# Depthwise taps on sixteen 32x32 tiles of TensorE, in halves between the projection's tiles

## The diff under test

TensorE takes 20 taps of each channel tile (24 of the last) on 32x32 tiles, sixteen matmuls to a round. `glu_rot` holds three copies of the frames, with the partitions moved by 32, 64 and 96; six DMAs per channel tile make them. TensorE's taps are cut into two halves of the frames: the first half stands between the two projection tiles of the next unit, the second behind them. VectorE keeps 11 taps (7 of the last tile) and adds eight sums of 288 columns from PSUM instead of two of 576. Behind the last unit the channel means are interleaved with the halves of the taps; the transposes of the newest frames move behind the variance, their copies from ScalarE to VectorE; the split of the second projection's second weight unit moves ahead of the layer norm on ScalarE and into it on VectorE. At the start, the tap weights for the moved copies are loaded by six DMAs instead of two and transposed as 18 rows instead of 7.

```diff
-PE_TAPS = 14
-PAIRS = PE_TAPS // 2
+ROTS = 4
+SET = 6
+PE_TAPS = ROTS * SET
+CROSS = PE_TAPS - SET
...
-            glu_swap = sb(mix, "glu_swap", [P, 2, FW])
-            diag = sb(mix, "diag", [P, 2, PE_TAPS, P // 2])
-            fold = sb(mix, "fold", [P, P // 2])
-            ccn = sb(mix, "ccn", [PAD, 2, D])
+            glu_rot = sb(mix, "glu_rot", [P, 2, ROTS - 1, FW])
+            diag = sb(mix, "diag", [P, 2, PE_TAPS, P // ROTS])
+            fold_2 = sb(mix, "fold_2", [P, P // 2])
+            fold = sb(mix, "fold", [P, P // ROTS])
...
+    ccn = [a[0:PAD].rearrange("p k t -> p (k t)")[:, 0:D] for a in (relu, relu2)]
...
+    def rounds(m):
+        return SET if isinstance(m, int) and m == KT - 1 else SET - 1
+    def pe_taps(m):
+        return [j * SET + n for n in range(rounds(m)) for j in range(ROTS)]
+    def dve_taps(m):
+        return [t for t in range(CONV) if t not in pe_taps(m)]
+    STEPS = CONV - ROTS * (SET - 1) + 2 * ROTS
+    def first_sums(m):
+        return 4 if m == KT - 1 else len(dve_taps(m))
...
         for m in range(KT):
             pool.wait_ge(slot_free[1], m + (tile0(U_PW1) // 2 + 1))
-            pool.wait_ge(taps_done, m + 1)
-            for b in range(2):
-                to, of = slice(b * (P // 2), (b + 1) * (P // 2)), slice((1 - b) * (P // 2), (2 - b) * (P // 2))
-                pool.dma_start(glu_swap[to, m % 2, :], glu[of, m, :]).then_inc(swapped[m % 2], 16)
-        pool.wait_ge(slot_free[0], tile0(U_PW2) // 2)
-        pool.wait_ge(slot_free[1], tile0(U_PW2) // 2)
-        pool.dma_start(cc_prompt[0, 0], ccn[:, 0, :]).then_inc(stored, 16)
-        pool.dma_start(cc_sample[0, 0], ccn[:, 1, :]).then_inc(stored, 16)
+            pool.wait_ge(taps_done, 2 * m + 2)
+            for j in range(1, ROTS):
+                at = P - j * (P // ROTS)
+                pool.dma_start(glu_rot[0:at, m % 2, j - 1, :], glu[P - at:P, m, :]).then_inc(moved[m % 2], 16)
+                pool.dma_start(glu_rot[at:P, m % 2, j - 1, :], glu[0:P - at, m, :]).then_inc(moved[m % 2], 16)
+        pool.wait_ge(edges_out, 2)
+        pool.dma_start(cc_prompt[0, 0], ccn[0]).then_inc(stored, 16)
+        pool.dma_start(cc_sample[0, 0], ccn[1]).then_inc(stored, 16)
...
         def diagonals(i, s):
             m = i * 2 + s
-            act.wait_ge(taps_done, m + 1)
-            for t in range(PE_TAPS):
-                w, at = (w_dw, m * CONV + t) if t < PAIRS else (dw_swap, m * PAIRS + (t - PAIRS))
+            act.wait_ge(taps_done, 2 * m + 2)
+            for t in pe_taps(m):
+                w, at = (w_dw, m * CONV + t) if t < SET else (dw_rot, m * CROSS + (t - SET))
                 ins = act.activation(diag[:, s, t, :], fold[:], ACT.Identity,
                                      scale=w[:].rearrange("p k c -> p (k c)")[:, bass.ds(at, 1)])
             ins.then_inc(diag_ready, 1)
...
-        act.wait_ge(gemm_done, tile0(U_PW2) - 1)
-        act.activation(ccn[:, 0, :], flat(0)[0:PAD, :], ACT.Copy).then_inc(slot_free[0], 1)
-        act.wait_ge(gemm_done, tile0(U_PW2))
-        act.activation(ccn[:, 1, :], flat(1)[0:PAD, :], ACT.Copy).then_inc(slot_free[1], 1)
+        split_hi(U_PW2, 0, 1)
         act.activation(no_use[:], eps[:], ACT.Sqrt)
...
-        phase(U_PW2, 4, squares_of(3, U_PW2, V_FFN + 8))
+        phase(U_PW2, 4, squares_of(3, U_PW2, V_FFN + 8), ahead=True)
...
-        def gated(i, d):
-            s = d % 2
-            pe.wait_ge(w_lo, i * 2 + (U_PW1 + d + 1))
-            for m in range(2):
-                pe.wait_ge(slot_free[m], i * 2 + tile0(U_PW1 + d) // 2)
-                first = isinstance(i, int) and i + d + m == 0
-                tile(s, m, x_h, x_l, (lambda k: pe.wait_ge(xl_ready, X_MIX1 + k + 1)) if first else None)
-        def add_taps(i, d):
-            m, s = i * 2 + d, d % 2
-            pe.wait_ge(diag_ready, m + 1)
-            pe.wait_ge(slot_free[1], m + (tile0(U_PW1) // 2 + 1))
-            pe.wait_ge(swapped[s], (i + d // 2) * 32 + 32)
-            pe.wait_ge(conv_ready, m + 1)
-            x = glu[:, m, :]
-            for t in range(PAIRS):
-                for c in range(2):
-                    for across in range(2):
-                        for r in range(2):
-                            rows, to = (slice(h * (P // 2), (h + 1) * (P // 2)) for h in (r, 1 - r if across else r))
-                            tap = t + PAIRS * across
-                            at = tap + c * CH
-                            src = glu_swap[rows, s, at:at + CH] if across else x[rows, at:at + CH]
-                            ins = pe.matmul(sum_ps(r, CH)[to, c, :], diag[rows, s, tap, :], src,
-                                            start=(t == 0), stop=(t == PAIRS - 1))
+        def taps_half(m, c):
+            s = m % 2
+            if c == 0:
+                pe.wait_ge(diag_ready, m + 1)
+                pe.wait_ge(slot_free[1], m + (tile0(U_PW1) // 2 + 1))
+                pe.wait_ge(moved[s], (m // 2 + 1) * 96)
+                if m:
+                    pe.wait_ge(conv_step, m * STEPS)
+            else:
+                pe.wait_ge(conv_step, m * STEPS + first_sums(m) + ROTS)
+            for n in range(rounds(m)):
+                for j in range(ROTS):
+                    for r in range(ROTS):
+                        rows, to = (slice(h * (P // ROTS), (h + 1) * (P // ROTS)) for h in (r, (r + j) % ROTS))
+                        tap = j * SET + n
+                        at = tap + c * CH
+                        src = glu_rot[rows, s, j - 1, at:at + CH] if j else glu[rows, m, at:at + CH]
+                        ins = pe.matmul(ps[to, 4 + r, 0:CH], diag[rows, s, tap, :], src, start=(n == 0),
+                                        stop=(n == rounds(m) - 1))
             ins.then_inc(taps_done, 1)
+        def gated(m, between, behind):
+            pe.wait_ge(w_lo, U_PW1 + m + 1)
+            for n in range(2):
+                pe.wait_ge(slot_free[n], tile0(U_PW1 + m) // 2)
+                tile(m % 2, n, x_h, x_l)
+                (between, behind)[n]()
...
-        gated(0, 0)
-        gated(0, 1)
-        add_taps(0, 0)
-        gated(0, 2)
-        add_taps(0, 1)
-        for i in range(1, KT // 2 - 1):
-            for s in range(2):
-                gated(i, s + 1)
-                add_taps(i, s)
-        gated(KT // 2 - 1, 1)
-        add_taps(KT // 2 - 1, 0)
-        for n in range(2):
-            pe.wait_ge(slot_free[n], tile0(U_PW2) // 2 - 1)
-        for n in range(2):
-            at = SEQ if n == 0 else SEQ + PAD + DEC
-            for k in range(KT):
-                ins = pe.transpose(flat(n)[0:PAD, k * P:(k + 1) * P], glu[:, k, at:at + PAD], ident[:])
-            ins.then_inc(gemm_done, 1)
+        together(U_PW1, 0, x_h, x_l, lambda k: pe.wait_ge(xl_ready, X_MIX1 + k + 1))
+        for m in range(1, KT):
+            gated(m, lambda: taps_half(m - 1, 0), lambda: taps_half(m - 1, 1))
         pe.wait_ge(slot_free[0], tile0(U_PW2) // 2)
-        for k in range(KT - 2):
+        for k in range(4):
             add_mean(k)
-        add_taps(KT // 2 - 1, 1)
-        add_mean(KT - 2)
+        taps_half(KT - 1, 0)
+        for k in range(4, KT - 1):
+            add_mean(k)
+        taps_half(KT - 1, 1)
+        add_mean(KT - 1)
         pe.wait_ge(slot_free[1], tile0(U_PW2) // 2)
-        add_mean(KT - 1)
         for j in range(2 * KT):
             c, k = j // KT, j % KT
             if j == 0:
@@ -1395,7 +1404,13 @@
             pe.wait_ge(cv_sq, j + 1)
             pe.matmul(sum_ps(1, CH)[:, c, :], mean_d[:], cv_sq_of(j), start=(k == 0), stop=(k == KT - 1))\
                 .then_inc(cv_var, 1)
-        keep_clock(30, 2)
+        pe.wait_ge(cv_std, 2)
+        for n in range(2):
+            at = SEQ if n == 0 else SEQ + PAD + DEC
+            for k in range(KT):
+                ins = pe.transpose(flat(2 + n)[0:PAD, k * P:(k + 1) * P], glu[:, k, at:at + PAD], ident[:])
+            ins.then_inc(edges_T, 1)
+        keep_clock(12, 2)
         by_halves(U_PW2, 0, x_h, x_l, lambda t, k: pe.wait_ge(cv_lo, t * KT + k + 1))
...
-        def glu_conv(i, s):
-            m = i * 2 + s
+        def gated_frames(i, d):
+            m, s = i * 2 + d, d % 2
             dve.wait_ge(slot_free[0], m + (tile0(U_PW1) // 2 + 1))
-            dve.wait_ge(gemm_done, i * 4 + (tile0(U_PW1 + s) + 2))
+            dve.wait_ge(gemm_done, i * 4 + (tile0(U_PW1 + d) + 2))
             u = at(glu, m)
             for to, ps_part, frames_ in ((PAD, ps[:, 2, 0:HALF], slice(0, HALF)),
                                          (PAD + HALF, ps[:, 3, 0:SEQ - HALF], slice(HALF, SEQ)),
@@ -1840,14 +1859,15 @@
                                                scalar=vecs[:, bass.ds(m + V_B1, 1)], in1=sig[:, s, frames_],
                                                op0=ALU.add, op1=ALU.mult)
             ins.then_inc(slot_free[1], 1)
+        def conv_taps(i, d, taps, first=0):
+            m = i * 2 + d
             dve.wait_ge(slot_free[1], m + (tile0(U_PW1) // 2 + 1))
```

(136 more changed lines are left out.)

## The program it belongs to

```python
u = xn @ w1 + b1
u = u[..., :D_MODEL] * jax.nn.sigmoid(u[..., D_MODEL:])
full = jnp.concatenate([buf.astype(u.dtype), u], axis=1)      # 30 frames of history ahead
y = lax.conv_general_dilated(full, w_dw[:, None, :], window_strides=(1,), padding='VALID',
                             dimension_numbers=('NWC', 'WIO', 'NWC'), feature_group_count=D_MODEL) + b_dw
y = jax.nn.silu(layer_norm(y, ln_g, ln_b))
return y @ w2 + b2, full[:, -(CONV_W - 1):]                   # CONV_W = 31 taps per channel
```

## Baseline

| what | value |
|---|---|
| time, median of 3 runs | 1392.53 us (1390.88 to 1393.76) |
| the profiled execution: time, span | 1393.9 us, 1392.2 us |
| granted TensorE clock over the span | 0.996 |
| TensorE matmuls / VectorE / ScalarE / GpSimd busy | 97% / 52% / 34% / 6% of the span |
| share of the chain that ended last: line 978 / line 1348 | 70% / 4% |
| taps on TensorE, first to last start | 783.0 to 924.6 us |
| TensorE's longest wait between 780 and 960 us for VectorE's `w_l` (line 1452) | 3.6 us, once |
| one DMA to `glu_swap`: size, issue to landing | 151.5 KB, 2.7 us |

### One profiled run, no edit

One profiled execution on the slowest core, in us unless ns is written; L12 is line 12 of the kernel. 1 busy time (PEld: TensorE's weight loads), 2 busy tenths in 40 slices (PEclk: granted clock), 3 DMA queues, 4 the chain that ended last, 5 costly groups with the idle time before them and its releaser, 6 DMA issues.

```text
span 1392.2 us, 26754 instructions
## 1 busy us (share of the span) xinstructions
PE 1356.1 (97%) x11210; PEld 1283.0 (92%) x11210; DVE 722.3 (52%) x1034; ACT 468.2 (34%) x743; POOL 81.6 (6%) x116
## 2 busy tenths in 40 slices
PE   6999999999999999999999999988999999999998
PEld 5999788779999999999998988867999999999998
DVE  6684568675544334334335789976544333334322
ACT  4221555534333123123123433236343213213121
POOL 5100100001100000000011000001100000000000
PEclk9999999999999999999999999999999999999999
DMA  5422410222222322222220222201222322222221
GB/s 170 156 73 87 148 32 1 82 83 92 86 89 78 99 75 91 91 91 91 91 90 32 80 80 71 80 17 61 91 74 79 97 84 91 91 91 91 91 77 49
DMA packets 105554, 115.61 MB, mean 83 GB/s; under 512 B 3725, under 2 KB 102648, under 8 KB 105209
## 3 DMA queue, kind: packets, MB, share of 16 engines
q1 hardware_dynamic: 102585, 101.46, 22.9%
q0 software_dynamic: 2816, 12.84, 2.9%
q10 hardware_dynamic: 64, 0.02, 0.0%
HBM read 104.61 MB, written 7.21 MB: 80 GB/s over the span
## 4 chain that ended last, share of the span: by engine, by line
PE 88%; DVE 6%; ACT 4%; issue 1%; DMA 1%; POOL 0%; SPq 0%; ACTq 0%; DVEq 0%; POOLq 0%
PE ps L978 70%; PE ps L1348 4%; PE ps L1111 4%; DVE rstd L1544 2%; PE ps L1128 1%; PE ps L1222 1%; PE ps L959 1%; PE ps L1161 1%; PE ps L1145 1%; PE ps L1001 1%; ACT w_h L578 1%; PE ps L963 1%; DVE w_l L1452 1%; PE ps L1358 1%; ACT xn L898 1%
## 5 line engine op out<-in xcount | busy, mean ns | idle before, releaser
L578 ACT ACTIVATE w_h<-w_raw 128x2048 fp32r<-128x2048 f32 x92 | 175.3, 1906 | 274.0 <-PE ps L978 270.6
L1452 DVE TENSOR_TENSOR w_l<-w_raw,w_h 128x2048 fp32r<-128x2048 f32 x92 | 211.7, 2302 | 106.4 <-ACT w_h L578 106.4
L978 PE MATMUL ps<-x_h,w_h 128*128 128x272 f32 x1216 | 256.5, 292 | 7.7 <-DVE resid L1790 3.4
L978 PE MATMUL ps<-x_h,w_l 128*128 128x272 f32 x1216 | 253.2, 290 | 0.0
L978 PE MATMUL ps<-x_l,w_h 128*128 128x272 f32 x1216 | 252.7, 290 | 0.0
L978 PE MATMUL ps<-xf_h,w_h 128*128 128x272 f32 x1024 | 212.2, 288 | 0.0
L978 PE MATMUL ps<-xf_h,w_l 128*128 128x272 f32 x1024 | 212.2, 289 | 0.0
L978 PE MATMUL ps<-xf_l,w_h 128*128 128x272 f32 x1024 | 211.3, 288 | 0.0
L978 PEld LDWEIGHTS ps<-x_h,w_h 128*128 128x128 f32 x1216 | 193.1, 190 | 13.5 <-issue 6.3
L978 PEld LDWEIGHTS ps<-x_l,w_h 128*128 128x128 f32 x1216 | 193.0, 190 | 0.0
L978 PEld LDWEIGHTS ps<-x_h,w_l 128*128 128x128 f32 x1216 | 191.6, 190 | 0.0
(11 more groups left out here) (259 smaller groups left out, 1636.9 us busy)
## 6 DMA issues: line engine op xcount, KB each, us to landing
w_raw<-in_w_ffn_up SPq DMA_DIRECT2D x32, 1024.0 KB, 5.4
w_raw<-in_w_ffn_down SPq DMA_DIRECT2D x32, 1024.0 KB, 5.1
w_raw<-in_w_in_ab SPq DMA_DIRECT2D x12, 1024.0 KB, 5.3
w_raw<-in_c_w_pw SPq DMA_DIRECT2D x12, 1024.0 KB, 5.7
w_raw<-in_w_out_ab SPq DMA_DIRECT2D x4, 1024.0 KB, 5.3
glu_swap<-glu POOLq DMA_DIRECT2D x16, 151.5 KB, 2.7
resid_scratch<-resid POOLq DMA_DIRECT2D x1, 2176.0 KB, 7.6
resid<-resid_scratch POOLq DMA_DIRECT2D x1, 2176.0 KB, 8.9
```

Source lines behind the costliest of these rows:

```text
L578: act.activation(w_h[s][:], w_raw[:, s], ACT.Copy).then_inc(w_hi, 1)
L978: ins = pe.matmul(ps[:, 2 * m + t, 0:HALF], a[s][:, k, w], b[:, k, t * HALF:(t + 1) * HALF], start=(k == 0 and q == 0), stop=(k == KT - 1 ...
L1452: dve.tensor_tensor(w_l[s][:], w_raw[:, s], w_h[s][:].bitcast(F32), ALU.subtract).then_inc(w_lo, 1)
```

## A guess before measuring

TensorE was taken to bound the convolution stage. 9.5 us up to the last unit's end, 9.5 us behind it and 2 us from the weight split made 21 us; less 4 us, this gave 1375.5 us, range 1367 to 1396.

## Measured

The kernel needs nearly the same time, 0.23% less.

| | time, median (range) | ratio to the kernel before |
|---|---|---|
| before, 12 runs | 1392.0 us (1390.88 to 1395.52) | |
| with the change, 12 runs | 1389.27 us (1385.29 to 1391.99) | 0.9977 [0.9967, 0.9988] |

The kernel became 0.23% faster, about 3 us where 17 were forecast. The profiled execution took 1389.3 us, its span is 1387.6 us at a granted clock of 0.997.

The account below looks back on a forecast made before the run.

Parts of the forecast that it names:

- The forecast of a faster kernel: Whole kernel: 1375.5 us predicted, with chances of 0.74 for faster, 0.05 for the same and 0.21 for slower.
- TensorE bounds the stage: Convolution: projection 12.22 us and taps 6.96 us per channel tile run back to back on TensorE, 19.2 us; VectorE keeps up.
- If a group of sixteen still lasts 0.249 us, the taps take 4.98 us and the period is 17.2 us.: Taps on TensorE: 20 groups per channel tile instead of 28, so the period falls 2.0 us from 19.2.
- the 17 us forecast: Whole kernel: 21 us of gains with 4 us taken off for array switches and late copies.
- The way to slower: Taps: sixteen matmuls can't be fed in 0.249 us; at 0.45 us a group, period 21.2 us, kernel about 1398 us.
- 9.5 us less behind the last unit: Chain from the last unit's end, 30.4 us before: about 21 us with transposes moved, fewer tap passes and interleaved means.
- ten passes less: Taps behind the last unit: 10 passes fewer, part of cutting that chain from 30.4 to about 21 us.
- 2 us from the early weight split: Second projection's second unit: most of a 3.6 us wait goes, layer norm pays about 1.5 us; 2 us net.
- 4 us off for switches and late copies: Deduction from the 21 us gain for more array switches and copies landing late, with six DMA issues of 0.62 us.
- 9.5 us earlier: Last unit's end: six tiles and the half tile ahead of it make it come about 9.5 us earlier.

## Looking back

### Why the prediction was wrong

The main cause of the measured gain lies outside the convolution. The larger table of tap weights moved the operands behind it in the on-chip memory by 352 bytes, and the large matmuls then started every 124.44 ns instead of 125.28. The kernel before with 352 unused bytes in that place and nothing else took 1386.37 us against 1393.45, 7.1 us less; the changed kernel with its operands put back on a multiple of 512 bytes took 1395.70 us, 2.3 us more than before (ratio 1.0019, interval 1.0009 to 1.0029). The change itself costs about 2 us, and its side effect on addresses returned about 6. The forecast of a faster kernel came out in its direction by luck: at equal addresses the kernel became slower.

- **TensorE bounds the stage.** Right. VectorE waited 27.2 us for TensorE's sums in the changed kernel, and with four tiles, where VectorE has 17 taps instead of 11, the period (projection and taps of one channel tile) stayed at 19.5 us.
- **"If a group of sixteen still lasts 0.249 us, the taps take 4.98 us and the period is 17.2 us."** This is the step that failed. A group is one pass of all matmuls that run side by side; ten make a half of a tile's taps. A half took 3.58 us, not 2.49, and the period was 19.5 us. Fourteen halves of five rounds lost 14 x 1.09 = 15.3 us against the forecast, the two longer halves of the last tile 2 x (4.27 - 2.99) = 2.6 us: 17.8 us, nearly all of the 19 us between the 17 us forecast and the loss of 2 us at equal addresses. The inference was from four matmuls that start within 0.02 us to sixteen. That four start together shows that tiles stream side by side, not that sixteen keep the pace of four. With eight matmuls a round took the 0.485 us of streaming, with sixteen 0.668 us; with half the columns the excess was about the same, 0.20 us instead of 0.18.
- **The way to slower: "sixteen small matmuls with their weight loads can't be fed in 0.249 us", but take 0.45.** It named the place of the miss; the size was between: 3.58 us for ten groups is 0.36 us. Its reason is not shown: with half the columns a group of sixteen took 0.22 us on the average, so that many can be fed in that time, and what makes the pause of about 160 ns in each round at full columns is open. At 0.36 us a group twenty taps on sixteen tiles cost TensorE what fourteen cost on four (3.58 against 3.56 us a half), so six taps moved from an engine that did not bound.
- **9.5 us less behind the last unit.** From the end of the last unit's projection to the last channel mean it took 23.0 us (906.03 to 929.01) instead of 30.4, so 7.4 us less. The taps there took 12.1 us instead of 14.0; the prediction spoke of ten passes less, by the kernels it is 34 groups instead of 56. The other 5.5 us are mostly transposes and waits for VectorE that are gone from there. But the last unit itself ended later.
- **2 us from the early weight split.** TensorE's wait of 3.6 us in front of the second projection's second unit is gone, but the split of 2.20 us, forecast as 1.5, now stood on the chain inside the layer norm. The stretch from the variance to that unit, into which the transposes moved too, shrank from 30.6 to 29.7 us, 0.9 us.
- **4 us off for switches and late copies.** About the right size. At equal addresses, counted from the norm ahead, the last projection matmul came 9.7 us later (160.2 against 150.5), where 9.5 us earlier was forecast. Of these 19.2 us the thirteen slower halves ahead of it make 14.2; about 5 us are left for late copies, switches and the two stalls of about a microsecond. They were not taken apart with sixteen tiles; with four, one more change to the small tiles and back per channel tile cost 0.36 us.
- **What the change's other half was worth.** With four tiles and all else of the change kept, the kernel took 1388.11 us against 1393.45 at the slow pace, ratio 0.9959 (0.9946 to 0.9973): the new order of the work gains 5.3 us, the sixteen tiles lose 7.6.
- **Not considered at all:** that a bigger constant table moves every operand allocated behind it. No step of the sum had a place for it.

### What to carry to other kernels

When two traces differ, first compare the pace of code that the change did not touch; if that differs, look at what moved in memory, and repeat the old kernel with only the move. Before more and smaller tiles are counted on, measure a round of them in the steady state: that four run side by side at full pace doesn't say that sixteen do. Taking work from an engine that waits for the other gave nothing here: VectorE waited for TensorE's sums with 17 taps (15.1 us) as with 11 (27.2 us).

### What the runs showed of the hardware

- The pace of float32 matmuls of 128x128 by 272 columns, each with its own weight load, depended on where the streamed operands lie: 125.28 ns with `x_h` beginning at multiples of 128 bytes (three addresses), 125.00 ns at an odd multiple of 64 (one execution), 124.44 ns at 32 above a multiple of 64, at a granted clock of 1.00, and the same to 0.02 ns in every stretch of both MLPs. Every second matmul of each starts 1088 bytes further on. On 8256 such matmuls the whole difference is 7 us.
- Sixteen 32x32 tiles streamed in waves of 0.27 and 0.24 us only at the start of a burst; sustained, a round of two waves of 288 columns took 0.668 us, 1.37 times its streaming, with starts mostly 16 to 18 ns apart and one pause of about 160 ns a round. Eight tiles kept the pace of streaming, 0.485 us a round. The Trainium skill's page "TensorE: Matmul & The Clock Gate", section "Measured speedup vs the span model", counts about 4 ns for each further tile of a pack; by that an estimate for a wave is 0.243 + 15 x 0.004 = 0.30 us. The trace doesn't agree for a sustained sequence: the mean wave is 0.334 us.
- Alternating between the array's forms cost little: with four tiles 6.21 us for 48 projection matmuls and 3.56 us for half the taps, against 12.22 and 6.96 us for twice that in one piece, so about 0.36 us per channel tile for one more change to the small tiles and back.
